# Earlier pooling scales, eight squares on VectorE, a later state load and half-row sums in a two-layer encoder kernel

## What was changed

The row of the scales is loaded by a DMA on ScalarE's queue, as the first step there, and the scale matmuls come first on TensorE. In the load order tile 1 comes behind the band matrices. The loads of the pooling state come six places later in SyncE's order. For the first two iterations of MLP chunk 0 (eight `up` banks of 256 columns) ScalarE writes relu into one of two halves of its buffer, and VectorE squares it. For tiles 14 and 15 the sum of squares is taken by halves of a row, each as soon as its last product is added; the first half's sum is scaled on POOL and enters the logarithm as its bias, and the store goes out by halves.

```diff
+LAST_SQUARES = {B21: (14, 0), T3: (15, 1), B22: (14, 1), T4: (15, 0)}
...
+        if step[0] == "product" and step[1] == len(ITS) - 1:
+            if step[2] in LAST_SQUARES:
+                seq.append(("square",) + LAST_SQUARES[step[2]])
+            if step[2] == B22:
+                seq.append(("final", 14))
+            if step[2] == T4:
+                seq.append(("final", 15))
+                seq.extend(to_final)
+                to_final.clear()
...
-    xloads(HALO)
+    seq.append(("scale_row",))
+    xloads(HALO, 0)
     seq.append(("first_loads", 0))
-    seq.append(("pool_scale",))
-    xloads(0)
+    xloads(1)
     seq.append(("first_loads", 1))
-    xloads(1)
     seq.extend([("first_loads", 2), ("first_loads", 3)])
     seq.append(("pool_h", HALO))
+    seq.append(("pool_scale",))
...
+def split_stats(t):
+    return t in GRP[HALVES[-1]]
+def square_on_dve(s):
+    return s[1] < 2 and CHUNKS[ITS[s[1]][0]][0] == "mlp"
...
     "pe": {
-        0: ["bqbbbbbmmmmmmbbbmbbbmmtttmmmtuuuuuubuubbbbbmmmmmmddddtddtddbbuuuuumtttuuuddddddbbbbbbmmmbbmmuuuu",
+        0: ["qbbbbbbmmmmmmbbbmbbbmmtttmmmtuuuuuubuubbbbbmmmmmmddddtddtddbbuuuuumtttuuuddddddbbbbbbmmmbbmmuuuu",
...
     "dve": {
-        0: ["vpbbvpbmmmmmmbbbmmmtttmmthhmbbbmhmmmmmdddddttbdddvvtttmhhdddddhdbhbbhmmmmbmdmmmmbddddtttdd",
+        0: ["vpbbvpbmmmmmmbbbmmmtttmmthhmuuuuuubuubbmhmmmmmdddddttbdddvvtttmhhdddddhdbhbbhmmmmbmdmmmmbddddtttdd",
...
     "act": {
-        0: ["hhhqbbhhhhbnnbnnbbhhuuhuuuuuubbbnnnnhhnbuuuuuuuuhhhbbbbnuuuunnbnnhhuhuuuhuuuubbnnbbuuuuuuuuuuuunnnu"],
+        0: ["jhqhhhbbhhhbnnbnnbbhhuuhuuuuuubbbnnnnhhnbuuuuuuuuhhhbbbbnuuuunnbnnhhuhuuuhuuuubbnnbbuuuuuuuuuuuunnnu"],
...
     "sp": {
-        1: ["xxyyxxyxxwwwwywxxsxwwwwwxwwxxxwwwwxxxxxlPOPoOPoOPoO"],
+        1: ["xyxyxxyxxwwwwywxxxwwwwwsxwwxxxwwwwxxxxxlPOPoOPoOPoO"],
...
+            if kind == "scale_row":
+                e.dma_start(out=psrow, in_=psrow_d).then_inc(in_psrow, 16)
...
+                if square_on_dve(s):
+                    wait_relu(j % 2)
+                    relu_read[j % 2] = s
+                    e.activation(out=relu[:, (j % 2) * 256:(j % 2) * 256 + n], in_=bank(kb)[:, 0:n], func=AF.Relu
+                                 ).then_inc(act_relu, 1)
+                    continue
...
+            elif kind == "square":
...
+                col = stat_col(t, 3 if s in halved else 4)
+                e.activation(out=junk[:, 0:512], in_=X[:, t, half * 512:(half + 1) * 512], func=AF.Square,
+                             accum_out=ss[:, col:col + 1]).then_inc(act_sq, 1)
+            elif kind == "final" and split_stats(s[1]):
...
+                e.activation(out=sd[:, col:col + 1], in_=ss[:, col:col + 1], func=AF.Ln,
+                             bias=ss[:, stat_col(t, 3):stat_col(t, 3) + 1], scale=1.0 / D).then_inc(act_st, 1)
...
+                e.activation(out=rs[:, col:col + 1], in_=sd[:, col:col + 1], func=AF.Exp,
+                             scale=-0.5).then_inc(act_rf, 1)
...
+            elif kind == "up":
+                it, fb = s[1:]
+                n = width(it)
+                e.wait_ge(act_relu, C.before["relu", s] + 1)
+                e.tensor_tensor(out=a_plain(it)[:, fb, 0:n], in0=relu[:, (fb % 2) * 256:(fb % 2) * 256 + n],
+                                in1=relu[:, (fb % 2) * 256:(fb % 2) * 256 + n], op=ALU.mult).then_inc(dve_ps, 1)
...
+            elif kind == "square":
+                e.wait_ge(act_sq, due("sq", s))
+                col = stat_col(s[1], 3)
+                e.tensor_scalar(out=ss[:, col:col + 1], in0=ss[:, col:col + 1], scalar1=1.0 / D, scalar2=EPS,
+                                op0=ALU.mult, op1=ALU.add).then_inc(pool_bias, 1)
...
             elif kind == "first_loads":
                 if s[1] == 0:
-                    e.dma_start(out=psrow, in_=psrow_d).then_inc(in_psrow, 16)
...
-                e.dma_start(out=y_d[t * 128:t * 128 + 128, :], in_=yo[k % NYO]).then_inc(out_y[k % NYO], 16)
+                cols = slice(s[2] * 512, (s[2] + 1) * 512) if split_stats(t) else slice(0, D)
+                e.dma_start(out=y_d[t * 128:t * 128 + 128, cols], in_=yo[k % NYO][:, cols]).then_inc(out_y[k % NYO], 16)
```

More of the change, by code:

```diff
@@ L320, in done_second @@
                 seq.append(("gfin_load",))
-            seq.extend(("final", t) for t in GRP[g])
-            to_final.extend(("scaled", t, half) for t in GRP[g] for half in range(2))
+            if it < len(ITS) - 1:
+                seq.extend(("final", t) for t in GRP[g])
+                to_final.extend(("scaled", t, half) for t in GRP[g] for half in range(2))
+            else:
+                seq.extend(("scaled", t, half) for t in GRP[g] for half in range(2))
         elif ci == LAST_CONV:
@@ L427, in plan @@
             ahead.extend([s for s in [next(work, None)] if s])
-    seq.extend(to_final)
-    assert not to_norm and not to_turn and not staging and not fetching
+    assert not to_norm and not to_final and not to_turn and not staging and not fetching
     return P
@@ L446, in fills @@
     if kind == "up":
-        return "A"
+        return "D" if square_on_dve(s) else "A"
     if kind in ("down", "down_halo", "cout", "product"):
@@ L492, in raises @@
         r["fin"] = 1
+    elif kind == "square":
+        r["sq"] = 1
     return r
@@ L497, in h_on_pool @@
     return t in (18,0,1,2,3,4,5)
+def split_stats(t):
+    return t in GRP[HALVES[-1]]
 WHO = {"pe": "pe", "bk": "pe", "dv": "dve", "av": "act", "r0": "act", "h0": "dve", "hp": "pool", "np": "dve",
        "rn": "act", "hb": "pool", "sm": "dve", "relu": "act", "uu": "act", "yy": "act", "ys": "dve", "w": "pool", "st": "sp",
-       "pf": "pool", "po": "sp", "rf": "act", "fin": "dve", "ht0": "sp", "ht1": "sp", "ht2": "sp"}
+       "pf": "pool", "po": "sp", "rf": "act", "fin": "dve", "sq": "act", "ht0": "sp", "ht1": "sp", "ht2": "sp"}
+def square_on_dve(s):
+    return s[1] < 2 and CHUNKS[ITS[s[1]][0]][0] == "mlp"
 def parts(s):
@@ L509, in parts @@
         return ["sp"]
+    if kind == "scale_row":
+        return ["act"]
     if kind == "pool_scale":
@@ L524, in parts @@
     if kind == "up":
-        return ["pe", "act"]
+        return ["pe", "act", "dve"] if square_on_dve(s) else ["pe", "act"]
     if kind == "npool":
@@ L538, in parts @@
     if kind == "scaled":
-        return ["dve", "sp"] if s[2] else ["dve"]
+        return ["dve"] + (["sp"] if s[2] or split_stats(s[1]) else [])
+    if kind == "square":
+        return ["act", "pool"] if s in (("square", 14, 0), ("square", 15, 1)) else ["act"]
     return ["act"]
-LETTERS = {"xload": "x", "first_loads": "y", "piece": "w", "pool_scale": "q", "pool_weights": "p", "pool_weights_s": "v",
+LETTERS = {"xload": "x", "scale_row": "j", "first_loads": "y", "piece": "w", "pool_scale": "q", "pool_weights": "p", "pool_weights_s": "v",
            "pool_state": "s", "small_loads": "l", "pool_h": "h", "pool_band": "b", "pool_mix": "m", "npool": "o",
            "norm": "n", "turn": "t", "up": "u", "down": "d", "down_halo": "a", "halo_sum": "k", "cin": "c",
[1 row of a table removed]
[1 row of a table added]
 FIRST = {
     "pe": {
-        0: ["bqbbbbbmmmmmmbbbmbbbmmtttmmmtuuuuuubuubbbbbmmmmmmddddtddtddbbuuuuumtttuuuddddddbbbbbbmmmbbmmuuuu",
+        0: ["qbbbbbbmmmmmmbbbmbbbmmtttmmmtuuuuuubuubbbbbmmmmmmddddtddtddbbuuuuumtttuuuddddddbbbbbbmmmbbmmuuuu",
              "dmmmmddbtbddttdddddttmmuuuuuuuubbbbddmmddddddddddbbbbtummmumuuuuududdduuuumtmddddddddddtttduuuuu",
@@ L751, in build_program @@
     in_first = [sem(f"in_first{k}") for k in range(8)]
+    act_sq, pool_bias = sem("act_sq"), sem("pool_bias")
+    halved = [("square", 14, 0), ("square", 15, 1)]
     dve_sum, pool_pf, out_mix = sem("dve_sum"), sem("pool_pf"), sem("out_mix")
@@ L880, in product_to, with wait_squared @@
         return {B11: (lo, 0), B21: (lo, 0), T2: (lo, 1), B22: (lo, 1), T1: (hi, 1), T3: (hi, 1), T4: (hi, 0)}[m]
+    def wait_squared(e, s):
+        if square_on_dve(s):
+            e.wait_ge(dve_ps, due("dv", s))
+        else:
+            e.wait_ge(act_ps, due("av", s))
     def wait_turned(e, s):
@@ L1078, in program_pe @@
                 off = COL[t] - COL[GRP[g][0]]
-                e.wait_ge(act_ps, due("av", ("up", it, 3)))
+                wait_squared(e, ("up", it, 3))
                 e.wait_ge(pool_w, due("w", ("piece", ci, 7)))
@@ L1149, in program_act, with wait_relu @@
         squared = [0]
+        relu_read = [None, None]
+        def wait_relu(half):
+            if relu_read[half] is not None:
+                wait_squared(e, relu_read[half])
         def stats(rows, t, ni, done):
             col = stat_col(t, ni)
-            if squared[0]:
-                e.wait_ge(act_ps, squared[0])
+            wait_relu(0)
+            wait_relu(1)
             e.activation(out=junk[0:rows, :], in_=X[0:rows, t, :], func=AF.Square,
@@ L1196, in program_act @@
                 e.wait_ge(pe_ps, kp + 1)
-                if squared[0]:
-                    e.wait_ge(act_ps, squared[0])
```

(29 more changed lines are left out.)

## What the kernel has to compute

```python
def rmsnorm(x, g):
    y = x * lax.rsqrt(jnp.mean(x * x, axis=-1, keepdims=True) + EPS)
    return y * g

def pool_mixer(h, hist, pos0, w_pool, pool_scale):   # trailing means of 2, 4, 8, 16 rows, minus the row
    ...
    out = jnp.einsum('blgc,gcd->blgd', d, w_pool).reshape(bsz, L, D_MODEL)
    return out * pool_scale, u[:, N - POOL_STATE:]

def sqrelu_mlp(h, w_up, w_down):                     # 1024 -> 4096 -> 1024
    a = jax.nn.relu(h @ w_up)
    return (a * a) @ w_down

def trunk(x, ...):
    for i in range(2):
        h = rmsnorm(x, norm_mix[i])
        dx = pool_mixer(h, ...) if i == 0 else conv_mixer(h, ...)
        x = x + dx
        x = x + sqrelu_mlp(rmsnorm(x, norm_mlp[i]), w_up[i], w_down[i])
    return rmsnorm(x, norm_final), new_pool, new_conv
```

## Where the time went without the edit

| what | before |
|---|---|
| time, median of 3 runs | 1322.13 us (1300.2 to 1322.72) |
| profiled execution, its time | 1301.91 us |
| its span, slowest core | 1300.4 us (cores 1294.2 to 1300.4) |
| TensorE busy | 1259.9 us, 97% |
| VectorE busy | 764.8 us, 59% |
| ScalarE busy | 581.7 us, 45% |
| POOL busy | 497.3 us, 38% |
| chain that ended last | PE 93%, ACT 3%, DVE 1%, issue 1% |
| granted TensorE clock in the 40 slices | 9, 8, then 9 throughout (tenths) |

### Profiler output for the unedited kernel

The page is one execution under the profiler, slowest core; times in us unless marked ns, Lnnn a source line. Parts: engine busy times, 40 slices in busy tenths (PEclk is TensorE's granted clock), DMA queues, the critical chain, the costliest instruction groups (busy, mean ns, idle before and its releaser), DMA issues.

```text
span 1300.4 us, 27306 instructions; the slowest of 8 cores (1294.2 to 1300.4 us)
## 1 busy us (share of the span) xinstructions
PE 1259.9 (97%) x8648; PEld 808.1 (62%) x8648; DVE 764.8 (59%) x1236; ACT 581.7 (45%) x1171; POOL 497.3 (38%) x672
## 2 busy tenths in 40 slices
PE   5899999999999999999999998999999999999996
PEld 3665667666766666654544444666666666666663
DVE  4677535444555545468888877655454546455766
ACT  6876544334333456642222235733333333334654
POOL 4626555433442221145655516451344334510000
PEclk9899999999999999999999999999999999999999
DMA  8661455354342611344443514862434263512222
GB/s 262 209 195 64 131 178 188 122 159 147 123 155 66 202 44 34 64 117 154 134 139 122 182 58 107 212 161 67 147 122 141 80 207 122 159 57 90 82 82 114
DMA packets 101064, 168.92 MB, mean 130 GB/s; under 512 B 43400, under 2 KB 68744, under 8 KB 100928
## 3 DMA queue, kind: packets, MB, share of 16 engines
q1 hardware_dynamic: 100928, 167.18, 41.0%
HBM read 122.21 MB, written 35.48 MB: 121 GB/s over the span
## 4 chain that ended last, share of the span: by engine, by line
PE 93%; ACT 3%; DVE 1%; issue 1%; DMA 0%; POOL 0%; ACTq 0%; DVEq 0%; SPq 0%; POOLq 0%
PE ps L1036 33%; PE ps L1058 28%; PE ps L1132 14%; PE ps L1071 5%; PE ps L1083 5%; PE ps L1143 4%; ACT junk L1156 2%; PE ps L1008 1%; PE ps L987 1%; PE ps L1021 1%; ACT aT L1212 1%; ACT relu L1201 0%; DMA X<-xin 0%; ACT sd L1159 0%; PE ps L1096 0%
## 5 line engine op out<-in xcount | busy, mean ns | idle before, releaser
L1345 DVE TENSOR_TENSOR X<-ps,X 128x512 f32<-128x512 f32 x441 | 304.6, 691 | 359.9 <-PE ps L1058 359.7
L1036 PE MATMUL ps<-hT,ring 128*128 128x256 bf16 (+1 forms) x4032 | 483.8, 273 | 0.1
L1036 PEld LDWEIGHTS ps<-hT,ring 128*128 128x128 bf16 x4032 | 395.0, 98 | 101.0 <-issue 1.7
L1058 PE MATMUL ps<-ring,aT 128*128 128x512 bf16 x1764 | 423.4, 380 | 5.1 <-DVE aT L1333 2.6
L1201 ACT ACTIVATE relu<-ps 128x512 f32<-128x512 f32 (+2 forms) x320 | 177.6, 555 | 443.7 <-PE ps L1036 417.1
L1058 PEld LDWEIGHTS ps<-ring,aT 128*128 128x128 bf16 x1764 | 171.9, 98 | 163.8 <-issue 10.6
L1507 POOL TENSOR_SCALAR ring<-stage,gcolsb 128x256 bf16<-128x256 f32 x320 | 160.2, 519 | 252.4 <-DMA stage<-wst 128.7
L1212 ACT ACTIVATE aT<-relu 128x512 bf16<-128x512 f32 (+2 forms) x320 | 188.1, 588 | 34.5 <-PE ps L1083 5.4
L1132 PE MATMUL ps<-hT,ring 128*128 128x512 bf16 (+2 forms) x960 | 193.3, 358 | 0.1
L1371 DVE TENSOR_TENSOR X<-ps,X 128x512 f32<-128x512 f32 x216 | 137.9, 683 | 43.6 <-PE ps L1083 40.4
L1132 PEld LDWEIGHTS ps<-hT,ring 128*128 128x128 bf16 x960 | 93.7, 98 | 95.2 <-issue 1.5
(11 more groups left out here) (84 smaller groups left out, 808.6 us busy)
## 6 DMA issues: line engine op xcount, KB each, us to landing
stage<-wst SPq DMA_DIRECT2D x152, 512.0 KB, 4.8
wmix<-outb SPq DMA_DIRECT2D x28, 896.0 KB, 4.9
ring<-wmix SPq DMA_DIRECT2D x49, 512.0 KB, 4.7
X<-xin SPq DMA_DIRECT2D x18, 512.0 KB, 8.7
y<-yo SPq DMA_DIRECT2D x18, 512.0 KB, 2.7
X<-wst SPq DMA_DIRECT2D x8, 512.0 KB, 8.2
wpf<-w_pool SPq DMA_DIRECT2D x2, 512.0 KB, 9.9
hT<-hb SPq DMA_TRANSPOSE x37, 3.1
```

The costliest lines, as they stand in the source:

```text
L1036: mm = e.matmul(bank(kb)[:, 256 * x:256 * x + n], w_sup_of(ci, fb // 2)[:, d, (fb % 2) * 128:(fb % 2) * 128 + 128], hT[:, d, c0:c0 + n], s ...
L1058: mm = e.matmul(bank(kb), sup_operand(it, m)[:, k, :], w_mix_of(ci, m)[:, k, :], start=opens_bank(s) and k == 0, stop=k == 3, skip_group_c ...
L1345: e.tensor_tensor(out=x, in0=bank(kb), in1=x, op=ALU.add).then_inc(dve_ps, 1)
```

## On the chip

New time over old: 0.9974, so close to no change.

| what | before | after |
|---|---|---|
| time, median of 21 runs each | 1300.2 us | 1296.74 us |
| ratio of the times | | 0.9974, 95% interval 0.9967 to 0.9981 |
| median span of a core, over all runs compared | 1295.6 us | 1291.55 us |
| profiled execution: its time | 1301.91 us | 1297.99 us |
| its span, slowest core | 1300.4 us | 1296.5 us |

The change makes the kernel 0.26% faster, 3.4 us of 1300 by the ratio: the forecast direction and within the range, but 3.4 us where 6.3 were summed up. In some executions of either kernel cores of one die or of both show a lower granted clock and a span longer by some per cent; the ratios and the medians of core spans leave these out, and with them the 1322 us of the first runs of before.

What follows compares the result with a forecast made beforehand. After the first 60 us TensorE bounds the kernel (97% busy), leaving gains only at head and tail. 3.5 + 1 + 1.8 = 6.3 us of 1300.4 gave 1294 us, range 1287 to 1316 us; within 2%: 0.93.

Steps and rivals of the forecast that it cites:

- The scales move into TensorE's idle head: Head: scale matmuls, 3.61 us behind the first band, fit into TensorE's 10.6 us idle; tile 2's squares start sooner; 3.5 us.
- VectorE's squares: Chain near 47.5 us: about three 0.42 us steps leave ScalarE, part given back by VectorE emptying banks; 1 us gained.
- Both together: Head and chain near 47.5 us: early scales 3.5 us plus squares moved to VectorE 1 us, added in the sum.
- The tail: Behind the last add: squaring halves as finished saves about 1.3 us, a half-size last store 0.5 us; 1.8 us.
- a last store of half the size: End of the kernel: storing only half as much last saves 0.5 us, part of the tail's 1.8 us.
- The later state load: Head: loading the pooling state later moves traffic and gives nothing by itself.
- The way to the other side: Head: VectorE's eight squares (3.4 us) delay emptying banks, tile 1's later load delays its band; about 1303 us.

## Afterwards

### Why the prediction got the direction and missed the size

The main cause of the measured gain is what the change takes off the head and the tail (scale matmuls ahead of the first band, squares on VectorE, half-row sums at the end), 5.8 us without the cost named next; the main cause of its being 3.4 us (ratio 0.9974) and not the 6.3 us forecast is a cost that the sum did not contain. The change makes ScalarE wait twice on the same semaphore ahead of almost every relu and row of squares, where it waited once. In the trace the step from relu to relu grew from 0.98 to 1.04 us, with two wait instructions of ScalarE's sequencer 0.05 us apart ahead of each relu and not one. With the second wait taken out of the changed kernel alone, the ratio to the kernel before was 0.9955 (0.9941 to 0.9970), 5.8 us, and the median core fell from 1291.55 to 1288.85 us; with it taken out of the kernel whose scales and squares were undone, the ratio fell from 1.0016 (1.0005 to 1.0026) to 0.9992 (0.9983 to 1.0001) and the median core from 1296.8 to 1294.2 us. In neither pair does the granted clock account for it: over cores and runs its mean is 0.9960 with the second wait and 0.9961 without in the first pair, 0.9960 and 0.9954 in the second.

The Trainium skill, Perfetto Trace Analysis, section "Identifying Dependency Chains", says that instructions that wait on several engines may get EventSemaphore instructions ahead of them for the further wait conditions. The trace agrees in that the further wait stands ahead of the relu as an instruction of its own, with 0.06 us more to the step, though here both waits were on one semaphore.

Point by point:

- *The scales move into TensorE's idle head, 3.5 us.* Held. The scale matmuls start at 2.67 us, the band of tile 2 at 16.60 us in place of 22.04. With the scales alone put back the ratio went from 0.9974 to 0.9997, 3.0 us.
- *VectorE's squares, 1 us, a part given back because VectorE empties banks.* The size was off: with the squares alone put back on ScalarE the ratio was 0.9992, so they are worth 2.3 us. With the scales early and the squares on ScalarE, the chain runs on ScalarE through relu and square of bank after bank from about 35 to 44.5 us, and each square of 0.42 us with its hand-over lies on it; VectorE's adds were no limit of that weight. The forecast counted about three squares from the chain of before, though the head it forecast had another chain. About 0.9 of the 2.3 us goes with the granted clock, which the forecast did not have (mean 0.9953 with the squares put back, 0.9960 without; an estimate, the missing share times the span).
- *Both together, 4.5 us.* With the second wait out of both kernels, the one with scales and squares undone ran at 0.9992 and the one with both at 0.9955: 4.8 us. With the second wait in, the kernel with both undone ran at 1.0016 and the changed one at 0.9974, 5.5 us: the two add up.
- *The tail, 1.8 us.* Held: from the last product matmul to the end 7.6 to 8.2 us on the eight cores, 9.5 to 9.6 before; with whole rows put back 9.6 to 9.9 us, ratio 0.9990. Of its terms, the 0.5 us for a last store of half the size came from no row: from the end of the last scaling to the end of the span the median of the eight cores is 2.8 us, 3.1 before, so about 0.3 us.
- *The later state load gives nothing by itself.* Held with the old head: with scales, squares and the second wait undone and the state still loaded late, the median core was 1.4 us below the kernel before, no more than the shorter tail gives. In the changed kernel it did not hold: with the state load alone put back, the ratio rose to 0.9993, 2.5 us, and the median core by 0.95 us. By which path was not found; 0.4 us of it goes with the granted clock (mean 0.9957 against 0.9960).
- *The way to the other side, VectorE's squares holding up the banks and tile 1's late load.* Did not come: without those squares the kernel is slower, and on core 0 the band of tile 1 waited 0.47 us.
- *What was not in the sum at all: the second wait*, 2.5 us (0.0019). It stands in the change as two waits where one was, ahead of each row of squares and likewise ahead of each relu, in ScalarE's loop, which runs on long after the two iterations that need them:

```diff
-            if squared[0]:
-                e.wait_ge(act_ps, squared[0])
+            wait_relu(0)
+            wait_relu(1)
```

So the failed step is the sum itself: 3.5 + 1 + 1.8 counted what the change moves, and nothing for what it adds to each of ScalarE's later steps, 2.5 us. Without that addition the sum of 6.3 us stands beside 5.8 us measured. That these two lie so close is in part luck: the squares and, in the changed kernel, the state load were worth more than forecast, the scales less, and the parts do not simply add up (put back one at a time, scales, squares, tail and state load cost 3.0 + 2.3 + 2.1 + 2.5 = 9.9 us by the ratios, where the whole is 5.8).

### What to carry to other kernels

Where a change splits a buffer and so doubles a dependence, look at what every step of the loop now waits for, also outside the place that needed the split, and wait once where both waits are the same. Compare the step of an engine's regular loop, start to start, in the traces before and after, even where no operation got longer: 0.06 us for each relu took back some two fifths of this gain (2.5 of 5.8 us). Price a term on the chain that the change will leave, not on the one that it removes.

### What the runs showed of the hardware that was not expected

The spread over the cores of one execution goes with the granted clock. TensorE's granted clock in four stretches of 25 us on core 0 of the changed kernel, span 1296.5 us (stretch, us, busy time of each engine, PEclk, DMA share, GB/s):

```profile
25.00:50.00 25.00, 19.54 (x224) 16.95 (x220) 16.96 (x30) 15.61 (x42) 16.28 (x19) 0.93 0.79 246
450.00:475.00 25.00, 23.95 (x216) 17.23 (x217) 11.69 (x23) 12.86 (x26) 7.63 (x13) 0.93 0.25 63
800.00:825.00 25.00, 20.34 (x129) 13.09 (x129) 15.69 (x23) 18.20 (x41) 10.96 (x11) 0.93 0.81 218
825.00:850.00 25.00, 22.93 (x144) 14.94 (x148) 13.42 (x21) 15.74 (x32) 17.89 (x19) 0.93 0.61 133
```

The same on core 3, span 1289.4 us:

```profile
25.00:50.00 25.00, 20.03 (x218) 16.02 (x219) 18.88 (x33) 18.06 (x47) 18.40 (x21) 1.00 0.89 267
450.00:475.00 25.00, 24.05 (x228) 17.36 (x226) 12.33 (x24) 15.35 (x31) 8.01 (x12) 1.00 0.17 43
800.00:825.00 25.00, 20.78 (x149) 14.12 (x150) 15.61 (x25) 20.28 (x43) 9.69 (x11) 1.00 0.85 208
825.00:850.00 25.00, 24.90 (x177) 17.15 (x176) 14.60 (x22) 14.01 (x28) 16.93 (x18) 1.00 0.59 135
```

On core 0 the first of these stretches holds 0.60 and 0.55 at 32 to 34 and 34 to 36 us, close to the lower of the clock's two levels (1.2 of 2.4 GHz), and 1.00 on both sides; TensorE had just waited 4.5 us for the identity. A clock of 0.93 over 25 us is 1.75 us of full clock not granted; core 0 had four such stretches and core 3 none, 7.0 us beside a difference of 7.1 us between their spans (not all of the 7.0 need lie on the path). The five cores with one such stretch or none ahead of the tail span 1289.0 to 1290.3 us, those with three or four (one of them at 0.95) 1295.1 to 1296.5 us. Before, six of the eight cores had a stretch like that at 25 to 50 us, after, two: 0.9 us of full clock for a core on average (an estimate from these stretches), a part of the head's gain that the prediction did not have. The slowest of eight cores sets the time, and in the profiled execution it was the one with the most of these stretches; over the runs a gain of 4.05 us in the median core became 3.4 us of time.
